# Gate and up products of three four-tile stages as seven half-depth products for each pair of tiles

**Profiler page.** One profiled execution on the slowest core, in us unless ns is written; L12 is line 12 of the kernel. 1 busy time (PEld: TensorE's weight loads), 2 busy tenths in 40 slices (PEclk: granted clock), 3 DMA queues, 4 the chain that ended last, 5 costly groups with the idle time before them and its releaser, 6 DMA issues.

```text
span 5050.5 us, 79363 instructions; the slowest of 8 cores (4995.7 to 5050.5 us)
## 1 busy us (share of the span) xinstructions
PE 4705.9 (93%) x25622; PEld 2213.2 (44%) x25622; DVE 3029.9 (60%) x4849; ACT 2043.2 (40%) x3057; POOL 1023.2 (20%) x838
## 2 busy tenths in 40 slices
PE   3999889998999999999999998999999999989997
PEld 1444344444444454444444443444444455534443
DVE  5557657665556756566753567575555566555554
ACT  4111656362555444421221127654535553524311
POOL 0001441111550101300200016312135200122101
PEclk9999999999899999999999999999999999999999
DMA  7988667756558664865642176556484535283324
GB/s 209 173 171 216 193 175 210 194 135 183 154 168 229 169 171 116 274 162 155 211 144 65 60 236 186 155 143 187 103 227 165 164 113 179 91 244 138 134 71 146
DMA packets 391538, 835.65 MB, mean 165 GB/s; under 512 B 151104, under 2 KB 184256, under 8 KB 387008
## 3 DMA queue, kind: packets, MB, share of 16 engines
q1 hardware_dynamic: 371056, 742.09, 47.5%
q0 software_dynamic: 20080, 88.48, 11.5%
HBM read 752.20 MB, written 234.88 MB: 195 GB/s over the span
## 4 chain that ended last, share of the span: by engine, by line
PE 73%; DMA 7%; ACT 6%; DVE 5%; issue 4%; POOL 2%; SPq 1%; DVEq 0%; ACTq 0%; POOLq 0%
PE ps L1451 44%; PE ps L1500 14%; PE ps L1513 6%; PE ps L1578 3%; PE ps L1615 3%; DMA hS<-arena 2%; PE ps L1598 2%; DMA arena<-wdS 2%; DVE arena L1931 2%; PE ps L1649 1%; POOL arena L1371 1%; ACT L1857 1%; DMA qS<-arena 1%; DMA mS<-arena 1%; POOL arena L1421 1%
## 5 line engine op out<-in xcount | busy, mean ns | idle before, releaser
L1451 PE MATMUL ps<-arena 128*128 128x512 bf16 x11264 | 2525.8, 382 | 111.9 <-ACT arena L1750 58.4
L1451 PEld LDWEIGHTS ps<-arena 128*128 128x128 bf16 x11264 | 1083.4, 98 | 1398.4 <-issue 161.9
L1500 PE MATMUL ps<-arena 128*128 128x512 bf16 x4620 | 1037.6, 386 | 83.8 <-DVE arena L2054 34.8
L1761 ACT ACTIVATE arena<-ps 128x512 f32<-128x512 f32 x704 | 419.3, 597 | 1243.9 <-PE ps L1451 1200.8
L1941 DVE SCALAR_TENSOR_TENSOR arena<-arena,ps 128x512 f32<-128x512 f32 x704 | 482.4, 685 | 714.8 <-ACT arena L1761 713.8
L1500 PEld LDWEIGHTS ps<-arena 128*128 128x128 bf16 x4620 | 452.2, 99 | 648.7 <-issue 147.6
L1371 POOL TENSOR_TENSOR arena<-arena 128x512 f32<-128x512 f32 (+1 forms) x326 | 443.6, 1361 | 1343.0 <-ACT arena L1724 1317.5
L1724 ACT ACTIVATE arena<-arena 128x512 f32<-128x512 f32 x448 | 272.7, 624 | 864.4 <-DVE arena L2054 415.3
L1513 PE MATMUL ps<-arena 128*128 128x512 bf16 x2560 | 596.5, 394 | 18.4 <-DVE arena L2109 11.6
L1957 DVE TENSOR_TENSOR arena<-ps,arena 128x512 bf16<-128x512 f32 x704 | 485.4, 689 | 165.7 <-PE ps L1451 149.1
L2054 DVE SCALAR_TENSOR_TENSOR arena<-ps,arena 128x512 f32<-128x512 f32 x420 | 314.1, 749 | 343.0 <-PE ps L1500 306.6
(11 more groups left out here) (75 smaller groups left out, 2663.7 us busy)
## 6 DMA issues: line engine op xcount, KB each, us to landing
arena<-wguS SPq DMA_DIRECT2D x242, 512.0 KB, 4.9
arena<-hS SPq DMA_DIRECT2D x180, 512.0 KB, 8.6
arena<-wdS SPq DMA_DIRECT2D x240, 352.0 KB, 5.3
arena<-ada_w SPq DMA_DIRECT2D x144, 512.0 KB, 6.5
hS<-arena SPq DMA_DIRECT2D x176, 256.0 KB, 5.3
hS<-arena SPq DMA_DIRECT2D x88, 512.0 KB, 6.1
arena<-hS SPq DMA_DIRECT2D x136, 256.0 KB, 5.5
wguS<-wgu POOLq DMA_DIRECT2D x66, 512.0 KB, 7.0
```

What stands on the lines that cost most here:

```text
L1451: mm = e.matmul(ps[:, b, :], lhsT=w[:, half, kc, :], rhs=yv[t % 4][:, kc, :], start=(kc == 0), stop=(kc == KC - 1))
L1500: mm = e.matmul(ps[:, b, :], lhsT=w[:, i, :], rhs=rhs[q][i], start=(first and i == 0), stop=(i == FH - 1), skip_group_check=not first)
L1761: e.activation(out=sgv[n % 2], in_=ps[:, g.bank(n, 0), :], func=AF.Tanh, scale=0.5).then_inc(s_tanh, 1)
```

**Timings so far.**

| | us |
|---|---|
| three runs | 5044.69, 5039.17, 5232.93; median 5044.69 |
| profiled execution | 5052.09, span of its slowest core 5050.5 |
| spans of the cores | 4995.7 to 5050.5 |
| TensorE busy | 4705.9 (93%), 25622 matmuls |
| VectorE / ScalarE / GpSimd busy | 3029.9 (60%) / 2043.2 (40%) / 1023.2 (20%) |
| matmuls of all gate stages (L1451) | 11264, 44% of the chain that ended last |

**Task.**

```python
def rmsnorm(x, g):
    xf = x.astype(jnp.float32)
    y = xf * lax.rsqrt(jnp.mean(xf * xf, axis=-1, keepdims=True) + EPS)
    return (y * g.astype(jnp.float32)).astype(x.dtype)
def modulate(h, shift, scale):
    return h * (1.0 + scale[:, None, :]) + shift[:, None, :]
def swiglu(y, w_gate, w_up, w_down):
    return (jax.nn.silu(y @ w_gate) * (y @ w_up)) @ w_down
...
    for l in range(DEPTH):                  # DEPTH = 2, D_MODEL = 1024, D_FF = 2816, SEQ = 4096, BATCH = 8
        mod = c_act @ ada_w[l] + ada_b[l]
        sh1, sc1, g1, sh2, sc2, g2, sh3, sc3, g3 = jnp.split(mod, N_ADA, axis=-1)
        y = modulate(rmsnorm(h, norm_g[l, 0]), sh1, sc1)
        h = h + 0.5 * g1[:, None, :] * swiglu(y, ffn1_wg[l], ffn1_wu[l], ffn1_wd[l])
...
        h = h + g2[:, None, :] * (mixed @ w_out[l])   # mixed: spatial gating and dilated attention of the normed h
        y = modulate(rmsnorm(h, norm_g[l, 2]), sh3, sc3)
        h = h + 0.5 * g3[:, None, :] * swiglu(y, ffn2_wg[l], ffn2_wu[l], ffn2_wd[l])
    return rmsnorm(h, final_g)
```

**Change tried.** In the three stages `O`, `A` of layer 1 and `O` of layer 1, the first `plain` hidden blocks (3, 2, 3) are computed as before. For the other 19, 20 and 19 a pair of tiles (a "lane": two in a stage) takes seven products of 4 matmuls each (`p` 1 to 7, depth halved into blocks 0 to 3 and 4 to 7), in place of four chains of 8 matmuls. The two lanes alternate in the order `ROUND`, which also begins the first two products of the next block. VectorE makes sums of the weights for each j (`quick_weights`, four instructions), sums of the normed tiles once in a stage (`quick_ys`, eight instructions of 128x2048), and adds partial results; ScalarE copies three of them out of PSUM for each lane and applies Silu itself instead of tanh. The ring of weights has three places in these stages. The room for the first weights and the sums of the down stage behind comes free by product (`quick_place`). The rows of the conditioning (`cond_rows`, 52 blocks that ran in `O` of layer 0) are split in 28 there and 24 in `A` of layer 1. About 40 entries of `PLACE` are new values; a few semaphores are merged.

```diff
+QP = 864.0
+
+
+ROUND = ((0, 5, 0), (1, 5, 0), (0, 6, 0), (0, 3, 0), (1, 6, 0), (1, 3, 0), (0, 1, 1), (0, 2, 1), (0, 7, 0), (1, 7, 0),
+         (1, 1, 1), (1, 2, 1), (0, 4, 0), (1, 4, 0))
...
+        self.l, self.w, self.tiles, self.slots, self.base, self.n0, self.p0, self.j0 = l, w, tiles, slots, base, n0, p0, j0
+        self.nt, self.wide, self.plain, self.quick, self.q0, self.r0 = len(tiles), wide, plain, plain < FC, q0, r0
 
         late = dict(late)
-        key = {(j, ti): j * self.nt + ti + late.get(ti, 0) * max(0.0, 1.0 - j / 8.0) for j in range(FC) for ti in range(self.nt)}
+        key = {(j, ti): j * self.nt + ti + late.get(ti, 0) * max(0.0, 1.0 - j / 8.0) for j in range(plain) for ti in range(self.nt)}
+        if self.quick:
+            key = {(j, ti): (0 if ti < 2 else ti, j, ti) for j, ti in key}
         self.order = sorted(key, key=lambda x: (key[x], x))
         self.rank = {x: i for i, x in enumerate(self.order)}
+        self.seq = []
+        if self.quick:
+            self.seq = [(plain, ln, p) for ln in (0, 1) for p in (1, 2)]
+            for j in range(plain, FC):
+                self.seq += [(j + nx, ln, p) for ln, p, nx in ROUND if j + nx < FC]
+        self.number = {x: i for i, x in enumerate(self.seq)}
+        self.qbase = base + len(self.order) * 2 * CH
+        self.end = self.qbase + len(self.seq) * QP
...
+    def banks(self, j):
+
+        a, b, x = (0, 1, 2), (3, 4, 5), 6
+        for _ in range(j - self.plain):
+            a, b, x = (a[1], a[2], x), (b[1], b[2], a[0]), b[0]
+        return a, b
...
     def slot(self, j):
-        return (self.j0 + j) % 6
+        return j % 3 if self.quick else (self.j0 + j) % 6
...
+        qsums = [gp[1], gp[2], yp[5], yp[7], gp[3], gp[0], gp[4], gp[5], yp[6]]
+        qplaces = [yp[4]] + WDP
...
-            A = add_gates(l, 0, (0, 1, 2, 3), (0, 1, 2, 3), 0, True, ((1, 10), (2, 14), (3, 17)) if l == 0 else ())
+            A = add_gates(l, 0, (0, 1, 2, 3), (0, 1, 2, 3), 0, True, ((1, 10), (2, 14), (3, 17)) if l == 0 else (), 2 if l else FC)
             M = A.end
-            B = add_downs(l, 0, (0, 1), (0, 1), gt + yp[5:8], WDP + [yp[4]], {0: "H"}, True)
+            B = add_downs(l, 0, (0, 1), (0, 1), qsums if l else gt + yp[5:8], qplaces if l else WDP + [yp[4]], {0: "H"}, True)
             M = B.end
-            C = add_downs(l, 0, (2, 3), (2, 3), gt + yp[5:8], B.after, {}, True)
+            C = add_downs(l, 0, (2, 3), (2, 3), B.sums, B.after, {}, True)
...
-            O = add_gates(l, 1, (4, 5, 6, 7), (0, 1, 2, 3), 0, True, ((2, 5), (3, 11)))
+            O = add_gates(l, 1, (4, 5, 6, 7), (0, 1, 2, 3), 0, True, (), 3)
...
-        cond(range(92, 144), s0["O"].base + 5000.0, s0["O"].end - 20000.0, False, [dn_end(s0["P"])])
+        cond(range(92, 120), s0["O"].base + 60000.0, s0["O"].end - 10000.0, False, [y_made(ynorm[0, 2, 7], 7)], HB)
+        cond(range(120, 144), s1["A"].base + 30000.0, s1["A"].end - 10000.0, False, [y_made(ynorm[1, 0, 3], 7)], HB)
...
+        def used(g, j):
+
+            return (s_up, g.last(j)) if j < g.plain else (s_qp, g.product(j, 1, 4))
...
+            if j >= (3 if g.quick else 6):
+                k = j - (3 if g.quick else 6)
+                return [used(g, k)], g.over(k) + 600.0
...
+        def quick_place(g, off):
+
+            end = (FC - 1, 1, 4)
+            return {yp[0]: (FC - 1, 0, 1), yp[1]: (FC - 1, 0, 2), yp[2]: (FC - 1, 0, 7), yp[3]: (FC - 1, 0, 3),
+                    yp[4]: (FC - 1, 1, 1), yp[5]: (FC - 1, 1, 2), yp[6]: (FC - 1, 1, 7), yp[7]: (FC - 1, 1, 3),
+                    gp[1]: (FC - 3, 1, 4), gp[2]: (FC - 2, 1, 4), gp[0]: end, gp[3]: (FC - 1, 1, 7),
+                    WDP[0]: (FC - 1, 1, 5), WDP[1]: (FC - 1, 1, 5)}.get(off, (FC - 1, 1, 6) if WD0 <= off < Z else end)
...
+                                if g.quick:
+                                    pos = g.ends(*quick_place(g, d.place[0][r])) + 300.0 + 50.0 * i
...
+                for j, ln, p in g.seq:
+                    yield g.begins(j, ln, p)
+                    w, (t1, t2), r = guv[g.slot(j)], g.tiles[2 * ln:2 * ln + 2], j - g.plain
+                    bk = g.banks(j)[ln]
+                    y1, y2, (T1, T2, T4), S = yv[t1 % 4], yv[t2 % 4], ysum(ln), wsum(j)
+                    ws, ys = 4 * (g.r0 + r), 8 * qn + 4 * ln
+                    if p == 1:
+                        lhs, rhs, b = w[:, 0, 0:4], y1[:, 0:4], bk[0]
+                        pe.wait_ge(*gu_no[g, j])
+                        for kc in range(KC):
+                            pe.wait_ge(*y_made(ynorm[g.l, 2 * g.w, t1], kc))
+                    if p == 2:
+                        lhs, rhs, b = w[:, 0, 4:8], y1[:, 4:8], bk[1]
+                    if p == 5:
+                        lhs, rhs, b = w[:, 1, 0:4], T1, bk[2]
+                        pe.wait_ge(s_wq, ws + 2)
+                        pe.wait_ge(s_yt, ys + 1)
+                    if p == 6:
+                        lhs, rhs, b = S[:, 1], T2, bk[0]
+                        pe.wait_ge(s_wq, ws + 3)
+                        pe.wait_ge(s_yt, ys + 2)
+                        pe.wait_ge(s_qg, g.added(j, ln, "G1"))
+                    if p == 3:
+                        lhs, rhs, b = S[:, 2], y2[:, 4:8], bk[2]
+                        pe.wait_ge(s_wq, ws + 4)
+                        pe.wait_ge(s_q5, g.copied(j, ln, 5))
+                        for kc in range(KC):
+                            pe.wait_ge(*y_made(ynorm[g.l, 2 * g.w, t2], kc))
+                    if p == 7:
+                        lhs, rhs, b = S[:, 0], y2[:, 0:4], bk[0]
+                        pe.wait_ge(s_yt, ys + 4)
+                        pe.wait_ge(s_qg, g.added(j, ln, "G2"))
+                    if p == 4:
+                        lhs, rhs, b = w[:, 1, 4:8], T4, bk[0]
+                        pe.wait_ge(s_yt, ys + 3)
+                        pe.wait_ge(s_qg, g.added(j, ln, "U2"))
+                    first = p in (1, 2, 5)
+                    if first:
+                        bank_free(b)
+                    for i in range(4):
+                        mm = e.matmul(ps[:, b, :], lhsT=lhs[:, i, :], rhs=rhs[:, i, :], start=(first and i == 0), stop=(i == 3),
+                                      skip_group_check=not first)
+                    mm.then_inc(s_qp, 1)
+                    if p in (2, 3):
+                        over[b] = (s_q5, g.copied(j, ln, p))
+                    if p == 4:
+                        over[b] = (s_hid, g.item(j, 2 * ln) + 1)
...
+                    def silu(j, ln, x):
+                        act.wait_ge(s_qg, g.added(j, ln, x))
+                        v = (G1v if x == "G1" else G2v)[ln]
+                        e.activation(out=v, in_=v, func=AF.Silu).then_inc(s_qs, 1)
+
+                    def copy(j, ln, p):
+                        act.wait_ge(s_qp, g.product(j, ln, p))
+                        if p == 2:
+                            if j >= FC - 2:
+                                act.wait_ge(s_hid, g.item(j - 1, 2 * ln) + 1)
+                            elif j > g.plain:
+                                act.wait_ge(s_qg, g.added(j - 1, ln, "G1"))
+                            else:
+
+                                for sm, v in quick_area(g):
+                                    act.wait_ge(sm, v)
+                            out = second(j, ln)
+                        else:
+                            act.wait_ge(s_hid, g.item(j - 1, 2 * ln + 1) + 1 if j > g.plain else g.n0 + 4 * g.plain)
+                            out = sgv[ln] if p == 5 else G2v[ln]
+                        e.activation(out=out, in_=ps[:, g.banks(j)[ln][1 if p == 2 else 2], :], func=AF.Identity).then_inc(s_q5, 1)
+
+                    for j in range(g.plain, FC):
+                        if j == g.plain:
+                            for ln in range(2):
+                                yield g.ends(j, ln, 2) + 200.0
+                                copy(j, ln, 2)
+                        for p in (5, 3):
+                            for ln in range(2):
+                                yield g.ends(j, ln, p) + 200.0
+                                copy(j, ln, p)
+                            if p == 5:
+                                yield g.ends(j, 1, 5) + 900.0
+                                silu(j, 0, "G1")
+                        for ln in range(2):
+                            yield g.ends(j, ln, 3) + 1900.0
+                            silu(j, ln, "G2")
+                        yield g.ends(j, 1, 3) + 2600.0
+                        silu(j, 1, "G1")
+                        if j + 1 < FC:
+                            for ln in range(2):
+                                yield g.ends(j + 1, ln, 2) + 200.0
+                                copy(j + 1, ln, 2)
...
+                    def gate1(j, ln):
+
+                        dve.wait_ge(s_qp, g.product(j, ln, 1))
+                        dve.wait_ge(s_q5, g.copied(j, ln, 2))
+                        if j > g.plain:
```

(166 more changed lines are left out.)

130 lines of the change are left out of this document (73 added, 57 removed), and 29 rows, old and new, of the table PLACE.

**Outcome.** Run time went down by 1.4%.

The kernel after takes 4966.53, 4964.05 and 4980.96 us, where the one before takes 5044.69 and 5039.17; the ratio is 0.9858, with a 95% interval of 0.9837 to 0.988. That is about 72 us, in the range that was given. Executions in which the cores of a die ran some per cent longer at a lower granted clock (5232.93 and 5335.2 us before, 5657.1 after, most of the experiments') are left out of this comparison, and the experiments are compared by the lengths of stages on the cores that held their clock there.

The account below looks back on a forecast made before the run. TensorE was taken to bound the kernel where the change acts: 5045 us before, minus 100 for matmuls removed, plus 14 of waits, plus 12 for down-stage starts, gives 4971 us, between 4942 and 5025.

Parts of the forecast that it names:

- the seven products take 464 matmuls off an engine that was busy without a gap: In the three changed gate stages, 464 fewer TensorE matmuls at 0.2158 us each save 100 us on the path setting the end.
- 14 us of waits within the rounds: In all three changed stages, VectorE instructions of 1.2 us between additions eat the slack, so TensorE waits about 14 us.
- 12 us for three starts of down stages: Places for the down stage's first weights and sums come free only in the last round: 4 us on each start.
- That VectorE would stand the load: VectorE has room: 8.5 us of work per 12.1 us round, reaching about 90% in O of layer 0 with conditioning rows.
- The slack of 2.6 to 3.5 us: In the rounds, an addition has 2.6 to 3.5 us until TensorE needs it; copy plus addition take 1.5 to 2.
- The rival: VectorE's in-order list makes TensorE wait 2 us every round, 116 us; with the starts, near 5073 us; slower: 0.03.

**Why the prediction was right in its time and wrong in its parts.**

The main cause of the result is the one forecast: the seven products take 464 matmuls off an engine that was busy without a gap, and at 0.2158 us each that is 100 us. The three gate stages became shorter by 25.2, 27.8 and 8.5 us, 61.5 in all; some 38.6 us of the 100 were lost again inside them. What failed is the sum of what the change costs and gives elsewhere. The losses were forecast as 14 us of waits within the rounds and 12 us for three starts of down stages, 26 in all; measured are 15.8 us in the middle of the stages, 17.3 at their ends and 5.5 at their starts. And a gain in stages without seven products, 13 us by the mean of the executions and 18 in the two profiles, was put at nothing. The forecast of 74 us meets the measured 72 by luck, because these two errors offset each other.

- That VectorE would stand the load: right. It was forecast at about 90% busy in the second feed-forward step of layer 0, with conditioning rows of 1.2 us between the additions, and with small waits. It was 82% busy, the weight sums took 0.42 us (0.4 was the estimate), and the conditioning rows cost nothing there: over 185 us of that stage TensorE ran 859 matmuls with no wait while 24 of these rows ran. The slack of 2.6 to 3.5 us that the prediction read from the order of the products was enough for one of them.
- That instructions of 1.2 us in VectorE's list would make small waits, 14 us over the three stages: this step failed, by its cause and its place; that the 15.8 us measured are near its size is luck. In the middle of the second feed-forward step of layer 0, where the conditioning rows run, and of the first one of layer 1 the waits are 0.5 and 0.4 us. In the second step of layer 1 they are 14.9, and that stage lost 27.5 us over its matmuls in all. The final norms of four tiles run beside it, and the prediction left them out. With these norms cut to 8 of 512 columns and without loads of ScalarE's function table the stage fell from 298.5 to 283.6 us, and the waits in its middle to 0.1. Without the loads alone (eight of 1.28 us on ScalarE, whose copies TensorE now waits for) the stage fell by 6.3 us, with GpSimd's adds cut alone by 2.8. In the kernel before, the same norms ran beside the same stage and its middle had no wait: the same work became dear beside the new chain of copies and additions. That its slack of 2.6 us is the reason is read from the order of the products and was not tried by itself.
- Nothing was forecast for the start of the products. In the second step of layer 1 the first 60 us lose 7.2 us, 2.1 before. On the profile's slowest core VectorE is idle for 4.4 us until the weights of the fourth block have landed, which it must sum, and TensorE then waits 3.5 us for a gate multiplication that stands behind those sums in VectorE's list. From late in that wait on the granted clock is 0.5, the lower of its two levels, for 6.8 us, and 13 matmuls behind the wait take 0.43 us each in place of 0.2158, some 2.8 us more. Seven of the eight cores show such a fall there, of 3.4 to 6.8 us, and none before the change. The first line is VectorE's, the second TensorE's (start us, us, instruction, idle before):

```profile
4529.31 0.42 DVE L2254 TENSOR_TENSOR arena<-arena 128x512 bf16<-128x512 bf16 x1 [4.42 <-DMA arena<-wguS]
...
4536.39 17.79 PE L1630 MATMUL ps<-arena 128*128 128x512 bf16 x68 [3.54 <-DVE arena L2167]
```

- That the down stages would start 4 us later each, 12 in all: this term was mis-sized, and its cost lies in another place. The lengths of the down stages changed by +1.1, -0.2 and -0.8 us. The price was paid ahead of them, in the last 30 us of the gate stages, where no products of a next block lie between: 6.8, 6.4 and 4.2 us, 17.3 more than before in all. Two parts of it were tried, about equal. With the down stage's sums moved behind the gate stage, the first two changed stages shortened by 2.7 to 2.8 us (and the down stages grew by 8); with the last block's copies, additions and Silu narrow by 2.4 to 2.8. The remainder was not taken apart.
- What the prediction put at nothing, the new `PLACE` entries in stages without seven products: in the old kernel with only the new entries the mixer and attention stages of the late tiles in layer 0 fell by 10.8 us, and in the kernel after by 11.2, so this part of the result is theirs, as far as one trace of the old entries can tell. The other 7 us of the two profiles (5.3 of them in the attention stages before) lie within the spread from core to core and from one execution to the next.
- The rival, VectorE making TensorE wait 2 us in every round, was wrong: over those 185 us, some 15 rounds, there was no wait.

**What to carry to other kernels.**

When matmuls are taken off an engine that runs without gaps, count them at the back-to-back rate, and then look for what else runs beside each stage: work on the other engines that made no wait under a loose chain (here norms, with their loads of ScalarE's function table and GpSimd's adds) can be what a tighter chain pays for. A software pipeline that fills its slack with the next block's products loses that slack in its last rounds, and work placed there for the next stage competes with it. Judge a change that comes with a new schedule stage by stage, since the schedule may earn a share of its own.

**What the runs showed of the hardware.**

VectorE's sum of two bf16 operands in SBUF (128x512) takes 0.42 us alone and 1.3 to 1.46 us while GpSimd adds f32 tiles back to back; with GpSimd's adds cut to 8 columns the mean over the stage went from 526 to 426 ns. The Trainium skill, "SBUF — State Buffer", section "Who interferes with whom", says that a VectorE instruction with two SBUF inputs contends with a GpSimd instruction that reads SBUF, and that the ports they share are an exclusive lock. The trace agrees that they contend (0.42 us against 1.3 to 1.46); what kind of lock it is, no run here shows.

A load of ScalarE's function table takes 1.28 us in every row. The Trainium skill, "ScalarE: Activation LUTs", section "What ACT_TABLE_LOAD costs", gives 1283 ns for it, which the trace confirms, and 1380 ns of drain besides, which these rows do not show: the load at 4611.23 us begins as the copy before it ends (4611.22), and the activation behind the first load begins 0.02 us after it.

Cores of one run were granted different clocks for the same stage: 0.98 and 0.89 in the mean over the 333 us from 67 us on, and the stage took 325.5 to 325.9 us on two cores against 353 to 355 on six, with the same instruction lists.
